# Separate slots for the conditioning tiles of the first feed-forward; the ring of eight slots for weights alone

**Profiler page.** One profiled execution on the slowest core, in us unless ns is written; L12 is line 12 of the kernel. 1 busy time (PEld: TensorE's weight loads), 2 busy tenths in 40 slices (PEclk: granted clock), 3 DMA queues, 4 the chain that ended last, 5 costly groups with the idle time before them and its releaser, 6 DMA issues.

```text
span 1870.1 us, 23040 instructions
## 1 busy us (share of the span) xinstructions
PE 1833.5 (98%) x8864; PEld 1543.4 (83%) x8864; DVE 1338.6 (72%) x1432; ACT 895.5 (48%) x1145; POOL 149.4 (8%) x308
## 2 busy tenths in 40 slices
PE   6999999999999999999999999999999999999998
PEld 6888877887888888899989788888888888888886
DVE  5998888888888888788666768787555555544444
ACT  4688543444444344554446546444444444444443
POOL 0000012211120000000000000111111121200000
PEclk9999999999999999999999999999999999999999
DMA  9998899999999999678882575999777776655553
GB/s 375 407 395 273 284 333 320 346 341 341 337 323 342 328 325 329 234 227 259 283 278 80 188 262 153 332 305 306 231 204 202 203 208 201 206 195 192 193 194 131
DMA packets 246123, 498.65 MB, mean 267 GB/s; under 512 B 26503, under 2 KB 37117, under 8 KB 245757
## 3 DMA queue, kind: packets, MB, share of 16 engines
q1 hardware_dynamic: 235408, 486.67, 77.6%
q0 software_dynamic: 9728, 9.98, 1.7%
q10 hardware_dynamic: 876, 0.53, 0.1%
HBM read 485.04 MB, written 2.10 MB: 260 GB/s over the span
## 4 chain that ended last, share of the span: by engine, by line
PE 85%; DVE 6%; DMA 4%; DVEq 2%; ACT 2%; issue 1%; SPq 0%; ACTq 0%
PE pair L1515 25%; PE pair L1517 25%; PE pair L1516 25%; PE pair L1564 2%; PE pair L1567 2%; PE pair L1566 2%; DMA raw<-in_w_up 2%; DVE w_lo L958 1%; DMA start_raw<-in_w_ada 1%; DVE start_acc L1000 1%; PE tps L1598 1%; DVE acc L972 1%; DVEq L999 1%; ACT w_hi L589 1%; DMA raw<-in_w_down 1%
## 5 line engine op out<-in xcount | busy, mean ns | idle before, releaser
L589 ACT ACTIVATE w_hi<-raw 128x1024 fp32r<-128x1024 f32 x634 | 668.0, 1056 | 866.1 <-PE pair L1517 396.0
L958 DVE TENSOR_TENSOR w_lo<-raw,w_hi 128x1024 fp32r<-128x1024 f32 x634 | 768.3, 1216 | 409.0 <-ACT w_hi L589 406.7
L1515 PE MATMUL pair<-w_hi,h_hi 128*128 128x512 f32 (+1 forms) x1656 | 645.7, 390 | 8.0 <-DVE w_lo L958 6.6
L1517 PE MATMUL pair<-w_hi,h_lo 128*128 128x512 f32 (+1 forms) x1656 | 642.8, 388 | 0.0
L1516 PE MATMUL pair<-w_lo,h_hi 128*128 128x512 f32 (+1 forms) x1656 | 642.5, 388 | 0.0
L1515 PEld LDWEIGHTS pair<-w_hi,h_hi 128*128 128x128 f32 x1656 | 311.2, 188 | 74.8 <-DVE w_lo L958 9.1
L1517 PEld LDWEIGHTS pair<-w_hi,h_lo 128*128 128x128 f32 x1656 | 311.2, 188 | 64.0
L1516 PEld LDWEIGHTS pair<-w_lo,h_hi 128*128 128x128 f32 x1656 | 311.4, 188 | 62.5
L972 DVE SCALAR_TENSOR_TENSOR acc<-raw,c_col,acc 128x1024 f32<-128x1024 f32 x210 | 269.8, 1285 | 25.6 <-DMA raw<-in_w_ada 6.9
L1515 PE MATMUL pair<-w_hi,hid_hi 128*128 128x512 f32 x704 | 274.9, 391 | 0.5 <-DVE w_lo L958 0.5
L1517 PE MATMUL pair<-w_hi,hid_lo 128*128 128x512 f32 x704 | 274.0, 389 | 0.0
(11 more groups left out here) (215 smaller groups left out, 908.1 us busy)
## 6 DMA issues: line engine op xcount, KB each, us to landing
raw<-in_w_ada SPq DMA_DIRECT2D x224, 512.0 KB, 4.5
raw<-in_w_gate SPq DMA_DIRECT2D x176, 512.0 KB, 4.5
raw<-in_w_up SPq DMA_DIRECT2D x176, 512.0 KB, 5.0
raw<-in_w_down SPq DMA_DIRECT2D x176, 512.0 KB, 4.7
start_raw<-in_w_ada SPq DMA_DIRECT2D x64, 512.0 KB, 9.1
raw<-in_w_in SPq DMA_DIRECT2D x56, 512.0 KB, 4.5
raw<-in_w_o SPq DMA_DIRECT2D x32, 512.0 KB, 4.3
y<-y POOLq DMA_DIRECT2D x304, 32.0 KB, 3.7
```

The costliest lines, as they stand in the source:

```text
L589: nc.scalar.activation(w_hi[:, w % HI_RING, :, 0:n], raw[:, r % RING, :, 0:n], ACT.Copy).then_inc(hi_ready, 1)
L958: nc.vector.tensor_tensor(w_lo[:, r % RING, :, 0:n], raw[:, r % RING, :, 0:n], w_hi[:, w % HI_RING, :, 0:n], ALU.subtract).then_inc(raw_us ...
L1515: nc.tensor.matmul(o, hi, wh, start=first and kk == 0, stop=False, skip_group_check=added)
L1517: ins = nc.tensor.matmul(o, lo, wh, start=False, stop=last and kk == 1, skip_group_check=added)
```

**Starting point.**

- median of 3 runs: 1875.02 us (1873.38 to 1875.92)
- the profiled execution: its own time, its span: 1871.93 us, 1870.1 us
- busy over the span: PE, weight load, VectorE, ScalarE: 98%, 83%, 72%, 48%
- granted TensorE clock, mean: 0.998
- DMA of 512 KB, issue to landing, median: w_gate, w_up, w_ada: 4.5, 5.0, 4.5 us
- chain that ended last: PE, VectorE, DMA: 85%, 6%, 4%

**Reference program.**

```
cond = silu(c)
mod = cond @ w_ada + b_ada                       # 9 vectors of 2048
sh1, sc1, gt1, sh2, sc2, gt2, sh3, sc3, gt3 = split(mod, 9)
h = rmsnorm(x, g_ffn1_pre) * (1 + sc1) + sh1
y = rmsnorm((silu(h @ w1_gate) * (h @ w1_up)) @ w1_down, g_ffn1_post)   # 2048 -> 5632 -> 2048
x = x + 0.5 * gt1 * y
... the mixer with sh2, sc2, gt2; the second feed-forward with sh3, sc3, gt3 ...
```

**Change tried.** The plan now gives every tile a slot number. Weights, and all tiles outside `gu1` and `down1`, go round the eight slots of `raw`. The A tiles of `gu1` go round four side slots: two in the place of the last block of `hid_lo` and `hid_hi`, two in the second row tile of `y`. Those of `down1` use the first two of these for the start of its first block, and then four slots in the place of `h_hi`. A load waits for the previous holder of its own slot; the first load into a side slot waits once for what was there. The order of tiles in the queue, the work of each engine and the number and size of transfers stay as they are.

```diff
+IN_LAST = (RING, RING + 1)
+IN_GU = (RING, RING + 1, RING + 2, RING + 3)
+IN_DOWN = (RING + 4, RING + 5, RING + 6, RING + 7)
+SLOTS = 2 * RING
...
+    slots, main, gu_side, down_side = [], 0, 0, 0
+    for name, blocks in sorted(pl.items(), key=lambda v: v[1][0].r):
+        for n, b in enumerate(blocks):
+            w = 0
+            for kind, _ in b.seq:
+                w += kind == "W"
+                if kind == "W" or name not in ("gu1", "down1"):
+                    slots.append(main % RING)
+                    main += 1
+                elif name == "gu1":
+                    slots.append(IN_GU[gu_side % len(IN_GU)])
+                    gu_side += 1
+                elif n == 0 and w <= 8:
+                    slots.append(IN_LAST[down_side % len(IN_LAST)])
+                    down_side += 1
+                else:
+                    slots.append(IN_DOWN[down_side % len(IN_DOWN)])
+                    down_side += 1
...
+        side_y = y[:, 1, :].rearrange("p (s c n) -> p s c n", s=2, c=2)
+        side_tiles = [side_lo[:, :, :], side_hi[:, :, :]] + [side_y[:, k] for k in range(2)] + [side_h[:, k] for k in range(len(IN_DOWN))]
+
+        def raw_tile(r):
+
+            return raw[:, slots[r]] if slots[r] < RING else side_tiles[slots[r] - RING]
+
+        def held_by(r):
+
+            return max((q for q in range(r) if slots[q] == slots[r]), default=None)
...
             def load(r, src, n=NB):
 
-                if r >= RING:
-                    before = r - RING
-                    if order[before] == "W":
-                        sp.wait_ge(w_used, order[:before + 1].count("W"))
-                    else:
-                        sp.wait_ge(raw_used, before + 1)
-                sp.dma_start(raw[:, r % RING, :, 0:n], src).then_inc(raw_landed[r % RING], 16)
+                before = held_by(r)
+                if before is None:
+                    if slots[r] == IN_GU[0]:
+                        sp.wait_ge(start_used, by_dve(4 * KD))
+                    if slots[r] == IN_GU[2]:
+                        sp.wait_ge(w_used, 2 * (2 * OPEN + 2) + 2)
+                    if slots[r] == IN_DOWN[0]:
+                        sp.wait_ge(w_used, pl["gu1"][-1].w_end)
+                elif order[before] == "W":
+                    sp.wait_ge(w_used, order[:before + 1].count("W"))
+                else:
+                    sp.wait_ge(raw_used, before + 1)
+                sp.dma_start(raw_tile(r)[:, :, 0:n], src).then_inc(raw_landed[slots[r]], 16)
```

More of the change, by code:

```diff
@@ L169, in make_plan @@
     taken = [(o, owner[:n + 1].count(o)) for n, o in enumerate(owner)]
-    return pl, tp, taken, order
+    return pl, tp, taken, order, slots
 def build(nc, A, const, out):
-    pl, tp, taken, order = make_plan()
+    pl, tp, taken, order, slots = make_plan()
     ctx = ExitStack()
@@ L203, in build @@
         tmp = sb("tmp", [P, 2, NB])
+        with nc.sbuf_tensor("side_h", [P, len(IN_DOWN), 2, NB], F32) as side_h:
+            pass
         h_hi = sb("h_hi", [P, KD, SEQ], F32R)
@@ L237, in build @@
             part.append(start.enter_context(nc.sbuf_tensor("part1", [P, OPEN_FF, TT, NB], F32)))
+        with ExitStack() as side:
+            last = (FB - 1) * DB * SEQ
+            side.enter_context(nc.sbuf_tensor("side_gap_hi", [P, last], F32))
+            side_hi = side.enter_context(nc.sbuf_tensor("side_hi", [P, 2, NB], F32))
+            side.enter_context(nc.sbuf_tensor("side_gap_lo", [P, last], F32))
+            side_lo = side.enter_context(nc.sbuf_tensor("side_lo", [P, 2, NB], F32))
         hid_hi = sb("hid_hi", [P, FF // P, SEQ], F32R)
@@ L280, in build @@
         mps = ctx.enter_context(nc.psum_tensor("mps", [P, 2, NB], F32))
-        raw_landed = [sem(f"raw_landed{i}") for i in range(RING)]
+        raw_landed = [sem(f"raw_landed{i}") for i in range(SLOTS)]
         small_landed = sem("small_landed")
@@ L350, in landed @@
         def landed(r):
-            extra = sum(q <= r and q % RING == r % RING for q in doubled)
-            return 16 * (r // RING + 1 + extra)
+            extra = sum(q <= r and slots[q] == slots[r] for q in doubled)
+            return 16 * (slots[:r + 1].count(slots[r]) + extra)
+        side_y = y[:, 1, :].rearrange("p (s c n) -> p s c n", s=2, c=2)
[4 more added lines that the diff above has]
+            return max((q for q in range(r) if slots[q] == slots[r]), default=None)
         N_X0, N_Y1, N_X1, N_QA, N_KV, N_YM, N_XM, N_Y2 = 0, 1, 3, 4, 5, 6, 8, 9
@@ L535, in load_heads @@
                         r = b.r + u
-                        sp.wait_ge(w_used if order[r - RING] == "W" else raw_used,
-                                   order[:r - RING + 1].count("W") if order[r - RING] == "W" else r - RING + 1)
+                        before = held_by(r)
+                        sp.wait_ge(w_used if order[before] == "W" else raw_used,
+                                   order[:before + 1].count("W") if order[before] == "W" else before + 1)
                         for k in range(2):
-                            sp.dma_start(raw[:, r % RING, k, :].rearrange("p (h e) -> p h e", h=heads),
-                                         src[:, k]).then_inc(raw_landed[r % RING], 16)
+                            sp.dma_start(raw[:, slots[r], k, :].rearrange("p (h e) -> p h e", h=heads),
+                                         src[:, k]).then_inc(raw_landed[slots[r]], 16)
                 four = (slice(0, 4), slice(4, 8))
@@ L582, in hi_unit @@
                 r, w = b.r_of(u), b.w + u
-                act.wait_ge(raw_landed[r % RING], landed(r))
+                act.wait_ge(raw_landed[slots[r]], landed(r))
                 if w >= HI_RING:
@@ L588, in hi_unit @@
                     nc.scalar.activation(w_hi[:, w % HI_RING, :, n:n + HEADS], forget[:, 2 * u:2 * u + 2, :], ACT.Copy)
-                nc.scalar.activation(w_hi[:, w % HI_RING, :, 0:n], raw[:, r % RING, :, 0:n], ACT.Copy).then_inc(hi_ready, 1)
+                nc.scalar.activation(w_hi[:, w % HI_RING, :, 0:n], raw[:, slots[r], :, 0:n], ACT.Copy).then_inc(hi_ready, 1)
             def square_x(k, n):
@@ L955, in lo_unit @@
                 if b is pl["win"][1]:
-                    nc.vector.tensor_tensor(w_lo[:, r % RING, :, n:n + HEADS], forget[:, 2 * u:2 * u + 2, :],
+                    nc.vector.tensor_tensor(w_lo[:, slots[r], :, n:n + HEADS], forget[:, 2 * u:2 * u + 2, :],
                                             w_hi[:, w % HI_RING, :, n:n + HEADS], ALU.subtract)
-                nc.vector.tensor_tensor(w_lo[:, r % RING, :, 0:n], raw[:, r % RING, :, 0:n],
+                nc.vector.tensor_tensor(w_lo[:, slots[r], :, 0:n], raw[:, slots[r], :, 0:n],
                                         w_hi[:, w % HI_RING, :, 0:n], ALU.subtract).then_inc(raw_used, 1)
@@ L963, in ada_unit @@
                 r, (half, j) = b.r + n, b.half(a)
-                dve.wait_ge(raw_landed[r % RING], landed(r))
+                dve.wait_ge(raw_landed[slots[r]], landed(r))
                 into = acc[:, 0:2, :]
@@ L968, in ada_unit @@
                         row_sums(2 * half - 1)
-                    ins = nc.vector.tensor_scalar(into, raw[:, r % RING], c_col[:, 1, 0:1], None, ALU.mult)
+                    ins = nc.vector.tensor_scalar(into, raw_tile(r), c_col[:, 1, 0:1], None, ALU.mult)
                 else:
                     dve.drain()
-                    ins = nc.vector.scalar_tensor_tensor(into, raw[:, r % RING], c_col[:, 1, j:j + 1], into,
+                    ins = nc.vector.scalar_tensor_tensor(into, raw_tile(r), c_col[:, 1, j:j + 1], into,
                                                          ALU.mult, ALU.add)
@@ L1513, in tile_products @@
                     lo = lhs_lo[:, k0 + kk, t * P:(t + 1) * P]
-                    wh, wl = w_hi[:, w % HI_RING, kk, 0:n], w_lo[:, r % RING, kk, 0:n]
+                    wh, wl = w_hi[:, w % HI_RING, kk, 0:n], w_lo[:, slots[r], kk, 0:n]
                     nc.tensor.matmul(o, hi, wh, start=first and kk == 0, stop=False, skip_group_check=added)
@@ L1532, in first_unit @@
                 for kk in range(2):
-                    wh, wl = w_hi[:, w % HI_RING, kk, :], w_lo[:, r % RING, kk, :]
+                    wh, wl = w_hi[:, w % HI_RING, kk, :], w_lo[:, slots[r], kk, :]
                     o = [pair[b.g % 2][:, t, :] for t in range(TT)]
@@ L1562, in turned_unit @@
                         at = slice(c * P, (c + 1) * P)
-                        wh, wl = w_hi[:, w % HI_RING, kk, at], w_lo[:, r % RING, kk, at]
+                        wh, wl = w_hi[:, w % HI_RING, kk, at], w_lo[:, slots[r], kk, at]
                         nc.tensor.matmul(o, wh, hi, start=first and kk == 0 and c % 2 == 0, stop=False,
```

**Forecast.** The prediction took TensorE to bound the kernel. It counted 6.2 us won in gu1 and nothing in down1: 1875.0 - 6.2 = 1868.8 us, between 1865.5 and 1873.0 us.

**Outcome.**

| | before | after |
|---|---|---|
| median | 1874.97 us (1873.07 to 1877.46, 6 runs) | 1863.15 us (1860.13 to 1865.05, 6 runs) |
| profiled execution: its own time, span | 1871.93, 1870.1 us | 1865.05, 1863.2 us |

What follows compares the result with a forecast made beforehand.

Steps and rivals of the forecast that it cites:

- That TensorE bounds the kernel and that all of its lost time reaches the end: Only TensorE's lost time in the first feed-forward can be won; the 6.2 us counted all lies on its path to the end.
- That fetch depth is what the slots change: Eight shared slots hold about 4.6 weights; the change makes that eight, so ScalarE should find its weights landed.
- The calculation by units (12 against 22 us of cover): At 2.7 us a unit, about 4.6 weights give 12 us of cover, and eight give 22 us.
- The size of the loss in gu1: From 200 to 500 us, 37 missing matmuls at 0.225 us are 8.3 us; three quarters, 6.2 us, counted as won.
- That down1 has almost nothing to win, and was put at nothing: From 500 to 750 us TensorE does 1110 matmuls, just the reference pace, with 0.8 us idle; gain counted: nothing.
- The forecast's lower bound: The fastest time in the predicted range for the whole kernel, 1865.5 us.
- The prediction's way to a slower kernel: In-order waits of the side slots hold weights back at the seams by some us, about 1878 us; slower given 0.04.

**Why the prediction named the cause and missed the size.**

**The main cause.** TensorE bounds the kernel, and before the change it lost time in the first feed-forward because weights were fetched too few units ahead. Weights and conditioning (A) tiles shared eight slots, which in the later gate and up blocks gives 8 x 16/28 = 4.6 weights. A unit keeps TensorE busy for 2.7 us, so that covers 12 us. In it lie the landing (median 5.0 to 6.3 us), the rounding on ScalarE (1.06 us), the remainder on VectorE (1.22 us), and whatever VectorE does in between. With slots of their own for the A tiles, eight weights are in reach, or 22 us. With the new slots kept but the weights in the first feed-forward held to five ahead of TensorE, the kernel took 1875.4 us beside 1873.9 us of the kernel before, ratio 1.0008 (0.9994 to 1.0021); held to six ahead it took 1863.6 us; with all eight, 1863.15 us. So with the new slots in place the depth carries the gain, and six would do. What the slots would give without more depth was not run: the five-ahead kernel was 2.3 to 5.1 us faster than the kernel before in the later gate and up blocks, where the shared ring held 4.6 weights, and 2.9 us slower in the first four blocks, where it held 5.3.

**What a late weight did before.** The chain of waits of the kernel before, ahead of the longest loss (start us, us, what):

```profile
287.42 7.06 DMA raw<-in_w_up
...
297.52 1.23 DVE w_lo L958
298.84 1.28 DVE acc L972
...
303.24 0.60 DVE hid_lo L1164
303.84 1.14 DVE w_lo L958
305.07 1.28 DVE acc L972
306.45 0.71 DVE acc L986
307.23 0.69 DVE part_sum L988
308.01 0.71 DVE acc L986
308.80 0.69 DVE part_sum L988
309.48 1.14 DVE w_lo L958
```

and TensorE's timeline at its end (start us, us, engine, line, operation, in brackets the idle time and its releaser):

```profile
308.38 0.39 PE L1517 MATMUL pair<-w_hi,h_lo 128*128 128x512 f32 x1
310.67 0.50 PE L1515 MATMUL pair<-w_hi,h_hi 128*128 128x512 f32 x1 [1.90 <-DVE w_lo L958]
```

As the chain has it, a transfer of 7.06 us (the median there is 6.3 us) took the lead that VectorE had; the sums, the column sums and the hidden block's remainder then stood before the next `w_lo`, and TensorE stood still for 1.90 us. The wait ends on VectorE, but it begins with the transfer. Both parts count: with the A tiles' sums in the first feed-forward cut to an eighth of their columns and the ring unchanged the kernel took 1869.3 us, 4.6 us less than the kernel before; with these tiles' transfers halved in bytes and VectorE's work unchanged it took 1863.3 us, 10.6 us less.

**That TensorE bounds the kernel and that all of its lost time reaches the end: right.** Each kernel was profiled twice. The later blocks of the first gate and up projection (gu1) went from 321.46 to 311.94 us in the first pair of profiles and from 318.65 to 311.90 us in the second; what follows the first down projection (down1) went from 1079.0 to 1079.8 us and from 1078.5 to 1078.3 us.

**That fetch depth is what the slots change: right**, by the kernels held to five and to six ahead. The calculation by units (12 against 22 us of cover) gave the direction. It could not give the threshold, which lies between five and six units.

**The size of the loss in gu1: the step that failed.** The prediction read 8.3 us of lost matmul time from one profile, between 200 and 500 us, and counted three quarters of it, 6.2 us, because VectorE is busy 87% of the time and some of its bursts might still get through. None did: in these blocks of the changed kernel no matmul starts more than 0.35 us after the one before it, and all delays above 0.24 us come to 0.2 us in sum. The 8.3 us were too small as well. They came from a count of 1295 matmuls against a pace of 888 in 200 us of the second feed-forward, which makes 1332 in 300 us. Without gaps the changed kernel starts 1337 there, 42 more than before, and 42 x 0.227 = 9.5 us. That is what the events of the first pair give (321.46 - 311.94), and it was 6.8 us in eight gaps, 1.4 us in seven matmuls at half the clock, and the rest in small delays of less than 0.2 us each. In the second pair the loss was 6.75 us, close to the 6.2 us counted: how much a single profile shows depends on the execution.

**That down1 has almost nothing to win, and was put at nothing: wrong.** It was judged by its 1110 matmuls between 500 and 750 us, just the same pace of 888 in 200 us. The changed kernel starts 1118 in these 250 us, so that pace was no measure of a stretch without losses; a count in a stretch also mixes short transposes with matmuls of 0.227 us. The events in both traces give 254.10 to 252.45 us, and 253.74 to 252.32 us: 1.4 to 1.7 us.

**What is not accounted for.** 9.5 + 1.65 = 11.2 us in the first pair of profiles and 6.75 + 1.4 = 8.2 us in the second, beside 11.8 us between the medians. The profiled executions of the kernel before took 1871.9 and 1871.8 us, both some 3 us under its median of 1875.0 us, so the usual execution is slower than the profiled ones. The prediction took a loss read from one of these off the median. That the loss varies from one execution to the next is shown by the two profiles (318.7 and 321.5 us); where the other 0.6 to 3.6 of the 11.8 us lie no profile shows, and the cause of this part stays open. Time varies outside the first feed-forward too: in the profile of the kernel held to six ahead, the second gate and up projection took 480.3 us, where the four profiles of the two kernels have 475.1 to 475.9 us. The forecast's lower bound left no room for a loss that varies.

**The prediction's way to a slower kernel** was that the in-order waits of the side slots hold weights back. They do not: ScalarE's waits for weights in flight vanish from 200 to 500 us, and the transfers run at 343 GB/s, where they had run at 331 GB/s. Nor did the weights have to land sooner: in these 300 us a transfer of `w_up` takes 5.9 us from issue to landing in the median, against 6.3 us before. The latency stayed and was covered.

The Trainium skill, in "Perfetto Trace Analysis", section "Optimization Strategy" (under "Identifying Performance Opportunities"), says that the same gap repeating on the engine that should be saturated can mean too few buffers for the next tile. The cause here is of that kind, but the trace agrees only in part: its gaps were neither alike nor regular, eight of 0.5 to 2.3 us from start to start in 321 us.

**What to carry to other kernels.**

When two streams share an in-order queue and a ring, count the ring in units of the stream that the bounding engine consumes, and compare that many unit times with the slowest landing, the work between landing and use, and the other work that can stand in the queue of the engines between. Here 5 units of 2.7 us, 13.6 us, were too few and 6 were enough, though the late transfer, the rounding and the remainder come to 7.06 + 1.06 + 1.22 = 9.3 us: the conditioning sums on VectorE stood between them. A long total of waits for transfers on a feeding engine says little (162 us of them with almost nothing lost on TensorE, 159 us with 5.5 us lost): what counts is TensorE's own gaps. If the feeding engine waits for the bounding one, as it did 103 times after the change and twice before, there is cover enough; the reverse does not hold, as with the halved conditioning transfers ScalarE never waited for TensorE to free a place in `w_hi` between 200 and 500 us, and almost nothing was lost there either. Measure a stage between events that both traces have, not by counts in windows, and when one fed engine's idle time has a cause that the change removes, count all of it, with a range wide enough for its variation between executions.

**What the runs showed of the hardware.**

- A gap can cost more than its length. After TensorE stood still for 1.90 us, its matmuls of 512 columns went on at 0.23 us for 1.6 us and then seven came at 0.43 us (the granted clock in that slice of 50 us was 0.97): 1.4 us on top. The kernel's second profile shows the same after its one gap of 2.5 us from start to start, and neither profile does after the gaps of up to 1.4 us. It does not always follow: in the kernel held to five ahead TensorE stood still for 1.95 us near 179 us, 2.3 us from start to start as here, and no matmul at 0.43 us came behind it. The paces of 0.43 and 0.23 us are those of the two levels of the clock, 1.2 and 2.4 GHz. The Trainium skill, in "TensorE: Matmul & The Clock Gate", section "Wait — 56ns, not 53.3ns?", has 426.7 ns and 215.7 ns for 512 columns at the two levels; the trace agrees on the first, and shows 0.227 us, 5% more, for this kernel's matmuls at the second.
- The opening of one and the same program differs between executions. In the kernel before, a group of 16 small matmuls on `start_acc` took 1.90 us once (from 33.95 us) and 3.51 us the other time (from 35.87 us), and what follows came 4 us later. The slower pace is that of the lower level of the clock, but the granted clock reads 1.00 from 30 to 40 us in both profiles, so that the clock is the cause is not shown. Of the eight profiles of this study three had the early full pace and five the late one; two profiles that differ by 4 us there say nothing of a change behind it.
